# A tuned kernel of six layers: order of products in the FFN's second gate-and-up block, two tiles of squares behind the gates, place of the outer mean

**Profiler page.** How to read it: one execution, slowest core, us unless ns; L and a number is a source line. 1 busy time by engine, 2 the same in 40 slices (tenths; PEclk the granted TensorE clock), 3 DMA queues, 4 the chain that set the end, 5 groups by cost and what they waited for, 6 DMA issues and landing times.

```text
span 2459.6 us, 51555 instructions
## 1 busy us (share of the span) xinstructions
PE 2444.0 (99%) x20322; PEld 2414.0 (98%) x20322; DVE 1728.3 (70%) x2434; ACT 1341.3 (55%) x2044; POOL 78.5 (3%) x77
## 2 busy tenths in 40 slices
PE   9999999999999999999999999999999999999999
PEld 9999999999999999999999999999999999999999
DVE  8878876668675586666755776687657766877656
ACT  5756664457564474445644654476446544766444
POOL 1000000002100000000000000000000000220000
PEclk9999999999999999999999999999999999999999
DMA  7325336555365556545555555534555655535553
GB/s 264 120 71 170 104 121 201 191 172 172 129 198 187 184 164 206 183 161 173 178 183 185 174 196 179 184 133 150 185 185 173 197 180 183 166 123 193 184 186 122
DMA packets 115377, 418.85 MB, mean 170 GB/s; under 512 B 12832, under 2 KB 14112, under 8 KB 114976
## 3 DMA queue, kind: packets, MB, share of 16 engines
q1 hardware_dynamic: 114096, 412.40, 51.0%
q0 software_dynamic: 560, 2.10, 0.3%
q10 hardware_dynamic: 576, 2.27, 0.2%
HBM read 414.62 MB, written 2.10 MB: 169 GB/s over the span
## 4 chain that ended last, share of the span: by engine, by line
PE 94%; DVE 3%; ACT 1%; issue 0%; DMA 0%; ACTq 0%; DVEq 0%
PE ps_gu L140 18%; PE ps_gu L146 17%; PE ps_gu L141 17%; PE ps_acc L140 9%; PE ps_acc L146 9%; PE ps_acc L141 9%; PE ps_acc L2733 1%; PE ps_acc L2291 1%; PE ps_misc L140 1%; PE ps_gu L2327 1%; PE ps_misc L146 1%; PE ps_misc L141 1%; DVE w_lo L100 1%; PE ps_sum L140 1%; PE ps_sum L146 1%; PE ps_sum L141 1%
## 5 line engine op out<-in xcount | busy, mean ns | idle before, releaser
L100 DVE TENSOR_TENSOR w_lo<-w_raw,w_hi 128x1024 fp32r<-128x1024 f32 x781 | 953.2, 1227 | 403.0 <-ACT w_hi L92 400.8
L140 PE MATMUL ps_gu<-xn_hi,w_hi 128*128 128x256 f32 x3832 | 1068.9, 283 | 2.3 <-DVE w_lo L100 1.8
L141 PE MATMUL ps_gu<-xn_hi,w_lo 128*128 128x256 f32 x3832 | 1050.7, 278 | 0.0
L92 ACT ACTIVATE w_hi<-w_raw 128x1024 fp32r<-128x1024 f32 x781 | 819.6, 1055 | 404.4 <-PE ps_gu L146 290.6
L146 PE MATMUL ps_gu<-xn_lo,w_hi 128*128 128x256 f32 x3832 | 1016.6, 278 | 0.0
L140 PEld LDWEIGHTS ps_gu<-xn_hi,w_hi 128*128 128x128 f32 x3832 | 717.7, 187 | 5.9 <-issue 3.7
L141 PEld LDWEIGHTS ps_gu<-xn_hi,w_lo 128*128 128x128 f32 x3832 | 719.0, 188 | 0.4
L146 PEld LDWEIGHTS ps_gu<-xn_lo,w_hi 128*128 128x128 f32 x3832 | 697.1, 188 | 0.2
L140 PE MATMUL ps_acc<-h_hi,w_hi 128*128 128x256 f32 x1496 | 423.2, 283 | 3.1 <-DVE h_lo L565 3.1
L146 PE MATMUL ps_acc<-h_lo,w_hi 128*128 128x256 f32 x1496 | 417.5, 279 | 0.0
L141 PE MATMUL ps_acc<-h_hi,w_lo 128*128 128x256 f32 x1496 | 417.0, 279 | 0.0
(11 more groups left out here) (479 smaller groups left out, 2570.0 us busy)
## 6 DMA issues: line engine op xcount, KB each, us to landing
w_raw<-in_w_dram SPq DMA_DIRECT2D x781, 512.0 KB, 3.8
const<-in_const_dram SPq DMA_DIRECT2D x1, 1216.0 KB, 8.6
distance_rows<-arena POOLq DMA_DIRECT2D x1, 1024.0 KB, 7.6
p_all<-distance_rows POOLq DMA_DIRECT2D x2, 512.0 KB, 6.4
p_all<-in_p_dram ACTq DMA_DIRECT2D x1, 1024.0 KB, 5.4
out_dram<-x_res SPq DMA_DIRECT2D x8, 128.0 KB, 1.9
x_res<-in_x_dram ACTq DMA_DIRECT2D x1, 512.0 KB, 6.6
x_res<-in_x_dram SPq DMA_DIRECT2D x1, 512.0 KB, 6.0
```

The costliest lines, as they stand in the source:

```text
L92: act.activation(self.w_hi[:, s, :], self.w_raw[:, r, :], ACT.Copy).then_inc(self.w_hi_ready.sem, 1)
L100: dve.tensor_tensor(self.w_lo[:, s, :], self.w_raw[:, c % NR, :], self.w_hi[:, s, :], ALU.subtract)\
L140: pe.matmul(out, self.w_hi[:, s, j0:j0 + width], rhs_hi, start=start, stop=False, skip_group_check=True)
L141: pe.matmul(out, self.w_lo[:, s, j0:j0 + width], rhs_hi, start=False, stop=False, skip_group_check=True)
```

**Timings so far.**

| | us |
|---|---|
| median of 3 runs | 2470.82 |
| lowest, highest run | 2462.33, 2471.83 |
| profiled execution, own time | 2461.63 |
| its span | 2459.6 |
| PE busy | 2444.0 (99%) |
| VectorE busy | 1728.3 (70%) |
| ScalarE busy | 1341.3 (55%) |

**Task.**

```python
def rmsnorm_2(x, gain):
    xf = x.astype(jnp.float32)
    y = xf * lax.rsqrt(jnp.mean(xf * xf, axis=-1, keepdims=True) + EPS)
    return (y * gain.astype(jnp.float32)).astype(x.dtype)

def swiglu(x, w_gu, w_down):
    g, u = jnp.split(x @ w_gu, 2, axis=-1)
    return (jax.nn.silu(g) * u) @ w_down

# first_block ends with rmsnorm(x, final_norm_w)
for layer in range(DEPTH_2):
    g = norm_gains[layer]
    h = x + 0.5 * swiglu(rmsnorm_2(x, g[0]), w_ffn_gu[layer, 0], w_ffn_down[layer, 0])
    xn = rmsnorm_2(h, g[1])
    ...                       # a mixer: hgrn2, mlstm, sliding window, hgrn2
    h = h + mix
    h = h + 0.5 * swiglu(rmsnorm_2(h, g[2]), w_ffn_gu[layer, 1], w_ffn_down[layer, 1])
    gate = jax.nn.sigmoid(rmsnorm_2(h, g[3]) @ w_ple_gate[layer])
    x = h + gate * (p[layer] @ w_ple_proj[layer])
```

**Modification.** Three parts. In block 1 of every FFN, the first chunk (gate) takes all 16 matmuls with x's high part first and then the 8 with its low part; before, the three of each tile went together. Behind the gates the eighth tile of squares is no longer added on VectorE: the fold leaves two tiles (0 and 7), and the matmul with the means is done on both, summing in PSUM. In the first FFN the matmuls for the two means move from the middle of block 1's first chunk to the end of block 0, and on VectorE `outer` comes ahead of two splits of weights, the second of which moves behind the scaling of block 0.

```diff
 class Norm:
-    def __init__(self, k, gain, squares=KD):
-        self.k, self.gain = k, gain
+    def __init__(self, k, gain, squares=KD, tiles=(0,)):
+        self.k, self.gain, self.tiles = k, gain, tiles
...
     def made(self):
         self.k.take(self.b, self.h0, self.l0, 1)
+        self.k.summed = self.tiles
...
-def fold_step(k, dve, n, a, squares, folded):
+def fold_step(k, dve, n, a, squares, folded, left):
...
         dve.wait_ge(*squares)
-        dve.tensor_tensor(a[:, 6, :], a[:, 6, :], a[:, 7, :], ALU.add)
+        if len(left) == 1:
+            dve.tensor_tensor(a[:, 6, :], a[:, 6, :], a[:, 7, :], ALU.add)
...
-def sum_rows(k, pe, n):
+def sum_rows(k, pe, n, tiles):
...
-    mm = pe.matmul(k.ps_sum[:, 0:S], k.means[:, :], k.xn[:, 0, :], start=True, stop=True, skip_group_check=True)
+    for m in tiles:
+        mm = pe.matmul(k.ps_sum[:, 0:S], k.means[:, :], k.xn[:, m, :], start=(m == 0), stop=(m == tiles[-1]),
+                       skip_group_check=True)
     if k.inner:
         mm = k.inner.sum(pe)
...
-            if not k.inner:
-                sum_rows(k, pe, k.norms)
+            sum_rows(k, pe, k.norms, k.summed)
...
-                for j in range(KD):
-                    mm = k.products(pe, k.ps_gu[t % 2][:, n * S:(n + 1) * S], c % NS, j * P, P,
-                                    k.xn_hi[:, j, :], k.xn_lo[:, j, :], False, j == KD - 1,
-                                    start=(n == 0 and j == 0))
-                    if t == 1 and n == 0 and j == 4 and k.inner:
-                        sum_rows(k, pe, k.norms)
+                out = k.ps_gu[t % 2][:, n * S:(n + 1) * S]
+                if t == 1 and n == 0:
+                    for j in range(KD):
+                        k.with_hi(pe, out, c % NS, j * P, P, k.xn_hi[:, j, :], j == 0)
+                    for j in range(KD):
+                        mm = k.with_lo(pe, out, c % NS, j * P, P, k.xn_lo[:, j, :], j == KD - 1)
+                else:
+                    for j in range(KD):
+                        mm = k.products(pe, out, c % NS, j * P, P, k.xn_hi[:, j, :], k.xn_lo[:, j, :], False, j == KD - 1,
+                                        start=(n == 0 and j == 0))
...
             behind = t == 0 and late[1]
+            if t == 0 and k.inner:
+                k.inner.outer(dve)
             if not behind:
                 k.lo(dve, g + AHEAD, i)
-                k.lo(dve, g + 1 + AHEAD, i)
+                if not (t == 0 and k.inner):
+                    k.lo(dve, g + 1 + AHEAD, i)
             if t == 0:
-                if k.inner:
-                    k.inner.outer(dve)
                 dve.wait_ge(*k("rstd_ready").at(k.norms))
             dve.wait_ge(k.chunk_done.sem, g + 2 + i * TURN)
             gu = k.ps_gu[t % 2][:, :].rearrange("p (n t) -> p n t", n=2)
             dve.tensor_tensor(gu, gu, k.rstd[:, :].unsqueeze(1).to_broadcast([P, 2, S]), ALU.mult).then_inc(sc.sem, 1)
+            if t == 0 and k.inner:
+                k.lo(dve, g + 1 + AHEAD, i)
...
 def ple(k, layer, next_gain):
...
-    nxt = None if next_gain is None else Norm(k, next_gain)
+    nxt = None if next_gain is None else Norm(k, next_gain, tiles=(0, 7))
```

More of the change, by code:

```diff
@@ L231, in fold_step @@
     def fold_step(self, dve, n):
-        fold_step(self.k, dve, n, self.k.xn, self.k("square_made").at(self.squares - KD + (4, 6, KD)[n]), "squares_folded")
+        fold_step(self.k, dve, n, self.k.xn, self.k("square_made").at(self.squares - KD + (4, 6, KD)[n]), "squares_folded",
+                  self.tiles)
     def made(self):
         self.k.take(self.b, self.h0, self.l0, 1)
-def fold_step(k, dve, n, a, squares, folded):
+        self.k.summed = self.tiles
+def fold_step(k, dve, n, a, squares, folded, left):
     step = k("square_step")
@@ L316, in fold_step @@
     def fold_step(self, dve, n):
-        fold_step(self.k, dve, n, self.squares, self.k("inner_square_made").at((4, 6, KD)[n]), "inner_folded")
+        fold_step(self.k, dve, n, self.squares, self.k("inner_square_made").at((4, 6, KD)[n]), "inner_folded", (0,))
     def sum(self, pe):
@@ L640, in ple @@
     proj = lambda m: k.ps_acc[:, m // 2, (m % 2) * S:(m % 2 + 1) * S]
-    n = k.norms
-    nxt = None if next_gain is None else Norm(k, next_gain)
+    n, summed = k.norms, k.summed
+    nxt = None if next_gain is None else Norm(k, next_gain, tiles=(0, 7))
     to_ffn = [c0 + KD - 1 + n + AHEAD for n in range(3)] if nxt else []
@@ L665, in _ @@
                 k.with_hi(pe, out(m), gc(m) % NS, j * P, P, xn_hi[:, j, :], j == 0)
-        sum_rows(k, pe, n)
+        sum_rows(k, pe, n, summed)
         for j in range(KD):
```

**Effect.** The edit saved 2.7% of the run time.

| | before | after |
|---|---|---|
| median, us | 2470.97 (4 runs) | 2403.34 (4 runs) |
| lowest, highest, us | 2462.33, 2471.83 | 2399.12, 2407.70 |
| ratio after to before | | 0.9734, 95% interval 0.9703 to 0.9766 |
| span of the profiled execution, us | 2459.6 | 2405.7 |
| PE busy, us | 2444.0 (99%) | 2392.4 (99%) |

A forecast was written before the change was run, and what follows sets the result against it. PE, busy 99% of the span, was taken as the bound. Terms of -4.0 (outer mean's move), +1.5 (added sums) and -0.5 (shorter `w_lo` waits) summed to -3.0 us; forecast 2467.5 us, range 2459 to 2473.

The forecast's parts named there:

- The order of the products: Block 1's first chunk, by high and low part: same matmuls and same semaphores, so 0.
- The outer mean's move: First FFN: the mean starts at about 370.25 instead of 372.50, so everything up to h_lo comes 2.25 us sooner.
- The wait for `h_lo`: PE's longest wait, ahead of the first FFN's first down product: from 3.1 to about 0.2 us.
- The new wait for the inner fold: End of block 0, first FFN: PE meets the sums before the inner squares are folded; 0.6 us, 1.0 at most.
- The clock was to hold: Behind the h_lo wait, granted clock 0.57 over 4 us cost 1.7 us; that cost was to go.
- 4.0 had been forecast: First FFN's start: gain of about 3.1 + 1.7 - 0.8 = 4.0 us if the clock holds.
- The second sum behind the gates: One more sum in each of three FFNs, at most 0.59 us each with its drain: +1.5 us in all.
- shorter waits for `w_lo`: PE's 1.8 us of waits in four places may shrink in three of them: -0.9 us at best, counted as -0.5.

The follow-up runs named there:

- the control: Changed kernel plus one unused 128x256 matmul in the products' format (x's high part on both sides) ahead of block 2's products; 2399.63 us, ratio 0.9717.

**Why the prediction was wrong.**

The forecast was 2467.5 us, a gain of 3 us (its own sum, -3.0 from 2470.8, makes 2467.8), and 2403.3 us were measured. One term of that sum failed, and it was worth over ten times all the others together.

**The order of the products was put at zero.** The prediction said that the same matmuls behind the same semaphores cost the same. They did not here. PE ran the same stream of product matmuls at one of two paces, both at a granted clock of 1.00: one every 113.3 ns or one every 118.9 ns, 885 or 843 in 100 us. Before, seven of the eight FFNs ran slow. With the sixteen high products first in block 1's first chunk (the ordered chunk) they ran quick, each 8.2 us shorter (174.9 to 166.7 us from its first silu to its last), 57.4 us in all. With the order alone put into the old kernel the kernel took 2404.6 us, and with all but the order 2450.2 us, against 2470.4 us for the old kernel beside them. The order is the main cause of the gain.

**What had made them slow.** The matmul with the means at the end of block 0 is the only one there in plain float32. Its two passes stand 215 ns apart, and the products behind it started 119 ns apart where those ahead of it had started 113 ns apart. In the old kernel, and in the new one without the order, the products behind it came in threes (the three matmuls of one tile), and all 11 FFNs where this matmul stood alone, with two passes, stayed slow. With the new order all 23 such FFNs of the profiled kernels had the quick pace back by the end of the ordered chunk. One such matmul added in block 2 of the changed kernel, result unused, made seven of eight FFNs slow again (2459.5 us). The same matmul in the products' format made none slow (2399.6 us). Behind the per-layer gates, where the changed kernel does this matmul on two tiles and so has four passes in a row, the order is less clearly the cause: with it 11 of 12 FFNs came back, without it 2 of 3 did. With the new order in block 2 as well the first FFN, slow after the change, turned quick in that chunk and took 166.2 us instead of 174.1.

**The outer mean's move was forecast rightly in mechanism and nearly in size, but its side effect was not seen.** The wait for `h_lo` was to shrink from 3.1 to about 0.2 us, and it is 0.2. The new wait for the inner fold was put at 0.6 us and is 0.4. The clock was to hold, and the stretch from 370 to 380 us, where the first FFN starts, shows a granted clock of 1.00 where it had been 0.90. The first FFN's last silu shows the sum of it where its pace is quick in both kernels. With the order alone, and the old wait kept, its silus are these (start of the first and the last):

```profile
L533 ACT ACTIVATE silu<-ps_gu x22: 384/386/388, 376.4 to 544.1; 128x256 f32<-128x256 f32 x22
```

With all three parts and one more matmul of the products' own format, which tips nothing:

```profile
L537 ACT ACTIVATE silu<-ps_gu x22: 383/384/386, 373.7 to 539.9; 128x256 f32<-128x256 f32 x22
```

The last one starts 4.2 us sooner, and 4.0 had been forecast. By the runs, all parts but the order gave some 5 us: 2404.6 us with the order alone, and 2399.1 and 2399.7 in the two lower runs after the change. In the profiled execution after the change, of 2407.7 us, it was more than given back. PE waited 0.20 us for `h_lo`, and products that had come every 113 ns came every 119 ns behind it (376.06 to 378.80 is 23 matmuls), so the first FFN took 6.4 us longer than before:

```profile
375.83 0.39 PE L140 MATMUL ps_acc<-h_hi,w_hi 128*128 128x256 f32 x1 [0.20 <-DVE h_lo L576]
376.06 0.28 PE L141 MATMUL ps_acc<-h_hi,w_lo 128*128 128x256 f32 x1
...
378.80 0.28 PE L140 MATMUL ps_gu<-xn_hi,w_hi 128*128 128x256 f32 x1
```

In five profiled kernels PE had such a wait of 0.20 to 0.26 us in this place. In all five the first products behind it were slow; in three they stayed so, in two (0.23 and 0.26 us) the quick pace was back within ten products by itself. So the wait can tip the pace but need not, and which of the two a run gets is chance as far as the traces show.

**The second sum behind the gates was priced too high.** It was put at +1.5 us in three FFNs, less 0.5 us of shorter waits for `w_lo`; these fell by 1.3 us. The row before the change shows PE waiting for `w_lo` right behind the sum. After it, in the second fence, the second sum's passes fill that time:

```profile
909.34 0.59 PE L362 MATMUL ps_sum<-xn,means 128*128 128x256 f32 x2
910.27 0.35 PE L140 MATMUL ps_gu<-xn_hi,w_hi 128*128 128x256 f32 x1 [0.34 <-DVE w_lo L100]
```

```profile
905.48 1.02 PE L366 MATMUL ps_sum<-xn,means 128*128 128x256 f32 x4
906.27 0.36 PE L140 MATMUL ps_gu<-xn_hi,w_hi 128*128 128x256 f32 x1
```

From the sum's start to the first product 0.93 us went by before (910.27 - 909.34) and 0.79 after (906.27 - 905.48): a small gain, not a cost. Without the order the four passes in a row also left two of the three FFNs behind gates quick, 16 us by the pace, which is most of why that kernel took 2450 us and not the 2468 expected of it.

**How the evidence was at hand.** The view of stretches of the kernel before already had 885 matmuls in 100 us of the first FFN and 844 in the second, both with PE busy throughout and the clock at 1.00. Its timeline also had the sum followed by sixteen low matmuls behind each gate stage, 118 ns apart, and the products behind those 113 ns apart. The prediction compared PE's waits and took a busy PE for a PE at its limit. The Trainium skill, "Perfetto Trace Analysis", section "Identifying the Most-Contended Engine", warns that the matmul busy share is a bad measure of how near a kernel is to its limit, since matmuls are pipelined. This trace agrees: 99% busy at both paces, 54 us apart. The Trainium skill's "TensorE: Matmul & The Clock Gate", section "Back-to-back issue gap", gives 262 cycles at 2.4 GHz as the isolated gap of a matmul of 256 columns, which is 109 ns, an estimate from that page, and says that in a stream of weight loads and matmuls both set the spacing. Both paces measured here lie above the isolated gap, 113.3 ns by 4 and 118.9 ns by 10.

**What stays open** is why PE has two paces. In the trace nearly every weight load starts 1 to 4 ns behind the start of the product ahead of its own, at either pace, and takes 187 or 188 ns. The products' own starts differ: at the quick pace they are 113 or 114 ns apart, at the slow one most are 117 to 119 apart and one in six, always from the first to the second product of a three, 123 to 125. What tips the pace is not separated either: behind the float32 matmul the second product started 0.31 us after the first, behind the short wait 0.22 us, and the control had no such break. Nor was it tried which feature of the ordered chunk brings the quick pace back. The trace shows it back after some thirteen matmuls of the high part, ahead of the low ones, and in the old kernel sixteen low matmuls in a row did it as well, behind all four gate stages. What both have in common is that they are not threes.

**What to carry to other kernels.**

Where PE is the limit, count its matmuls per microsecond in stretches that should be alike, before any wait is looked at: equal busy shares and equal clocks can hide 5%. If one stretch is slower, go to its first matmul and see what stood ahead of it; here it was one float32 matmul in a stream of another format, or a wait of 0.2 us. Where such a pace lasts until something changes it, a few reordered matmuls behind each such place are worth a run. And where the runs of one kernel lie in steps, compare runs of the same step: here one step was 8 us, more than all the parts that the forecast had counted.

**What the runs showed of the hardware.**

- PE kept one of two paces, 113.3 or 118.9 ns from one 128x256 product to the next, through a whole FFN of 166 to 175 us, at a granted clock of 1.00, the 2.4 GHz level, for both.
- A float32 matmul of two passes, met at the quick pace with products in threes behind it, led to the slow pace in 18 of 18 FFNs: 7 in the old kernel, 4 without the order, 7 where one was added in block 2. The one of two passes that met the slow pace led to the quick one. Four such passes in a row, with threes behind them, left two of three FFNs behind gates quick.
- Sixteen product matmuls in a row with x's low part behind such a float32 matmul were 118 ns apart, and the products behind them 113 ns, behind all four gate stages of the old kernel.
- A wait of 3.1 us and the lower clock behind it (granted 0.57 over 4 us, so at the 1.2 GHz level for most of it) were followed by the quick pace in the old kernel, and a wait of 3.2 us was with the order alone. Waits of 0.20 to 0.26 us in the same place were followed by the slow pace in three kernels of five.
